# One inference step of a two-path encoder on eight cores: weights moved past 128 stationary tokens, split in two, and one recurrent chunk with a carried state

## The edit

Each core now has 128 tokens in every stage after the stream (before 160 and 76), in chunks of 128: the stream is four chunks, and the last one is the core's own. Seven of the cores overlap by 64 tokens; the eighth has the first 64 prompt tokens and the 64 sample tokens. Activations are the stationary side (128 x 128), and weights move in rows of 512. Of the 196 weight blocks of the path that runs, 152 are split and take three products for every 128 inputs by 512 outputs; only the 22 blocks of the second half of each FFN's up projection stay plain, with the weights stationary and 128 tokens moving. The recurrence uses one chunk of 128 queries with a state computed from the three chunks before it. The ring has 13 blocks, four split blocks are held. Activations are turned by transposes between stages, and norms are sums along a row. Queries now stand between the keys and the values, so that the value projection is issued while the attention's elementwise part runs. Both paths of the program are rewritten in this way.

```diff
-W = 160
-OWN, NQ = 74, 76
-RUNS = (("A", LAST), ("B", 0)) + tuple(("A", w) for w in WINDOWS) + (("B", 1),)
-NRAW, NSP, AHEAD = 12, 3, 2
+CH = 4
+LAST = CH - 1
+FAST = (("A", LAST), ("K", LAST), ("Q", 0), ("V", LAST), ("B", 0))
+NRAW, NSP = 13, 4
...
+def ffn_items():
...
+    a0, a1 = a(0), a(1)
+    seq = a0[:2] + [("X",)] + a1[:2] + a0[2:] + a1[2:] + v(0, (0, 1))
+    for j in range(1, FG):
+        if j + 1 < FG:
+            seq += a(j + 1) + v(j, (j + 1,))
+        else:
+            seq += v(j)
+        seq += d(j - 1)
+    return seq + d(FG - 1)
...
+def stage_blocks(kind):
+
+    ffn = [i for i in FSEQ if i[0] in "avd"]
+    if kind == "A":
+        return ([("wk", g) for g in range(4)] + [("wq", g) for g in range(4)] + [("wv", c, g) for c, g in BY_COLUMN]
+                + [("wo", c, g) for c, g in BY_COLUMN] + [("out", c, g) for c, g in IN_HALVES] + ffn)
+    if kind == "K":
+        return [("ka", c, g) for c, g in IN_HALVES]
+    if kind == "Q":
+        return [("qb", c, g) for c, g in BY_COLUMN]
+    if kind == "V":
+        return [("va", c, g) for c, g in BY_COLUMN]
+    return [("ob", c, g) for c, g in IN_HALVES] + ffn
+
+
+def plain(name):
+
+    return name[0] == "v"
...
-            def window_block(b, out, src, width, n, first=True, last=True, k0=0, wait=None):
-
-                ready(b)
-                for k in range(n):
-                    if wait is not None:
-                        wait(k0 + k)
-                    ins = mm(out[:, 0:width], wraw[:, b % NRAW, k * P:(k + 1) * P], src[:, k0 + k, 0:width],
-                             start=(first and k == 0), stop=(last and k == n - 1))
-                ins.then_inc(out_full if last else w_used, 1)
+            def split_block(b, k0, nk, width, outs, wait=None, end=KT - 1):
+
+                ready(b)
+                s = SPLIT[b] % NSP
+                for kk in range(nk):
+                    k = k0 + kk
+                    if wait is not None:
+                        wait(k)
+                    hi, lo = whi[:, s, cut(kk, width)], wlo[:, s, cut(kk, width)]
+                    for out, x_hi, x_lo in outs:
+                        mm(out, x_hi(k), hi, start=(k == 0), stop=False)
+                        mm(out, x_hi(k), lo, start=False, stop=False)
+                        ins = mm(out, x_lo(k), hi, start=False, stop=(k == end))
+                        if k == end:
+                            ins.then_inc(out_full, 1)
+                if k != end:
+                    ins.then_inc(w_used, 1)
...
+                    elif what == "v":
+                        f = at[0]
+                        j, i = divmod(f, 4)
+                        if i == 0:
+                            out["v"] = take(USE[r, "v", j])
+                        ready(b)
+                        for k in range(KT):
+                            ins = mm(out["v"][:, cut(i, P)], wraw[:, b % NRAW, cut(k, P)], xf[:, k, :], start=(k == 0),
+                                     stop=(k == KT - 1))
...
-                    window_block(b0 + OFF_Q + i, take(USE[r, "q", i]), xn, W, KT)
-                def output_gate(h):
-                    window_block(b0 + OFF_O + h, take(USE[r, "o", h]), xn, W, KT)
+                def output_gate(c):
+                    b = b0 + 16 + 4 * c
+                    out = take(USE[r, "o", c])
+                    for g in range(4):
+                        if b + g in SPLIT:
+                            split_block(b + g, 2 * g, 2, HALF, [(out, *own)])
...
+                for i in range(PAIRS):
+                    out = take(USE[r, "num", i])
+                    copied(pe, USE[r, "s", i // 2])
+                    for e in range(2):
+                        h = 2 * i + e
+                        mm(out[:, cut(e, VW)], sdec[:, h, :], vtok[:, w, h, :], start=True, stop=False)
+                        ins = mm(out[:, cut(e, VW)], qwf[:, i, e, :], state[:, i, :], start=False, stop=True)
+                    ins.then_inc(out_full, 1)
...
+            def prep(b, most=None):
+                for s in made.due(b, most):
+                    c = SPLIT_BLOCKS[s]
+                    dve.wait_ge(w_high, s + 1)
+                    v.tensor_tensor(wlo[:, s % NSP, :], wraw[:, c % NRAW, :], fb(whi[:, s % NSP, :]), ALU.subtract
+                                    ).then_inc(w_split, 1)
```

More of the change, by code:

```diff
@@ L75, with group @@
 LN_EXP = "natural_log_exp_and_others"
[L78 to L97, removed]
+def group(j):
+    return 4 * j, min(4, FT - 4 * j)
@@ L100, in plan, with __init__, add, gate_steps @@
+def plain(name):
+    return name[0] == "v"
+class Order:
+    def __init__(self):
+        self.at, self.total = {}, {}
+    def add(self, kind, key, n):
+        self.at[kind, key] = self.total.get(kind, 0)
+        self.total[kind] = self.at[kind, key] + n
+def gate_steps(r, w):
+    return 6 + (w > 0), 11 + (r == 0)
 def plan():
-    block, first, use, where, turns, release, fill = 0, {}, {}, [], [0] * BANKS, [], {}
+    order = Order()
+    first, blocks, use, where, turns, release, fill = {}, [], {}, [], [0] * BANKS, [], {}
@@ L104, in plan @@
     inside, nxt, held = 0, 0, ()
-    for r, (kind, ws) in enumerate(RUNS):
-        first[r] = block
+    for r, (kind, w) in enumerate(RUNS):
+        first[r] = len(blocks)
+        blocks += [(kind, w, name) for name in stage_blocks(kind)]
         def new(*name, full=True):
@@ new lines, in halves, with ffn @@
+        def halves(what, between=None, before_last=None):
+            new(what, 0, full=False)
+            goes_on(2)
+            new(what, 1, full=False)
+            goes_on(2)
+            if between:
+                between()
+            goes_on()
+            ends(what, 0)
+            goes_on()
+            if before_last:
+                before_last()
+            ends(what, 1)
+        def ffn():
+            nonlocal held
+            order.add("norm", (r, "x"), 1)
+            order.add("xs", (r, "x"), 2)
+            order.add("ffn", r, 1)
+            for what, *at in FSEQ:
+                if what == "X":
+                    new("xT", 1)
+                elif what == "T":
+                    new("T", at[0])
+                elif what == "a":
+                    j, g = at
+                    if g == 0:
+                        new("a", j, full=False)
+                    if g == len(a_blocks(j)) - 1:
+                        ends("a", j)
+                    else:
+                        goes_on()
+                elif what == "v":
+                    f0, n = group(at[0] // 4)
+                    if at[0] == f0:
+                        new("v", at[0] // 4, full=False)
+                    if at[0] == f0 + n - 1:
+                        ends("v", at[0] // 4)
+                    else:
+                        goes_on()
+                else:
+                    if at[0] == 0:
+                        held = (new("y", 0, full=False), new("y", 1, full=False))
+                    if at[0] == FT - 1:
+                        filled("y", 0)
+                        ends("y", 1)
+                    else:
+                        goes_on()
+            held = ()
@@ new lines, in plan @@
+        if kind == "A":
+            order.add("a", r, 1)
+            order.add("xs", (r, "in"), KT * (1 + (w > 0)))
+            order.add("ga", r, gate_steps(r, w)[0])
+            order.add("gd", r, gate_steps(r, w)[1])
+            order.add("xs", (r, "h"), 2)
+            for t in range(w + 1):
+                new("kc", t, full=False)
+            goes_on(3)
+            for t in range(w):
+                filled("kc", t)
+            ends("kc", w)
+            new("gates")
+            new("qc", full=False)
+            goes_on(3)
+            ends("qc")
+            held = tuple(new("vc", 0, t, full=False) for t in range(w + 1))
+            goes_on()
+            new("rrow")
+            goes_on()
+            new("qT")
+            goes_on()
+            new("kTm")
+            for t in range(w):
+                filled("vc", 0, t)
+            ends("vc", 0, w)
+            held = ()
+            held = tuple(new("vc", 1, t, full=False) for t in range(w + 1))
+            goes_on(2)
+            new("cols"), new("gb", 0), new("gb", 1)
+            goes_on()
+            new("s", 0), new("s", 1)
+            for t in range(w):
+                filled("vc", 1, t)
+            ends("vc", 1, w)
+            held = ()
+            new("qwT")
+            if w:
+                for i in range(PAIRS):
+                    new("st", i)
+            new("o", 0, full=False)
+            goes_on(3)
+            ends("o", 0)
+            for i in range(PAIRS):
+                new("num", i)
+            new("o", 1, full=False)
+            goes_on(3)
+            ends("o", 1)
+            if r == 0:
+                for i in range(PAIRS):
+                    new("state", i)
+            new("hT", 0)
+            halves("out", lambda: new("hT", 1), lambda: new("xT", 0))
+            ffn()
+        elif kind == "K":
```

(177 more changed lines are left out.)

2348 lines of the change are left out of this document (1219 added, 1129 removed).

## The computation

```python
proj = rmsnorm(x, g_norm) @ w_in                      # (1024 -> 512 q, 512 k, 1024 v, 1024 o, 16 gates)
h, c, n, m = mlstm_scan(q, k, v, li, lf, c0, n0, m0)  # 8 heads, 64 x 128 state, decays from the gates
h = h * lax.rsqrt(jnp.mean(h * h, axis=-1, keepdims=True) + NORM_EPS)
x = x + (h.reshape(B, T, D_MODEL) * g_out * jax.nn.sigmoid(o)) @ w_out

def conv_ffn(x, g_norm, w_up, w_conv, b_conv, w_down, prev):   # twice; D_FF = 2816
    u = rmsnorm(x, g_norm) @ w_up
    a, val = u[..., :D_FF], u[..., D_FF:]
    ext = jnp.concatenate([prev, a], axis=1)
    acc = b_conv + sum(w_conv[i] * ext[:, i:i + T] for i in range(3))
    return (jax.nn.gelu(acc) * val) @ w_down, ext[:, -2:]

kv = rmsnorm(x, g_kv_norm) @ w_kv                     # shared K and V, after the first FFN
q = rmsnorm(x, g_mix_norm[1]) @ w_sb_q
a = jnp.exp(log_beta + log_keep_after)                # stick-breaking weights, strictly causal
x = x + (a @ v) @ w_sb_o                              # then the second FFN and a final rmsnorm
```

## The kernel as it stood

| | before |
|---|---|
| median of 3 runs | 564.67 us (564.63 to 566.61) |
| span of the profiled execution | 562.7 us on the slowest core (559.2 to 562.7 us over the 8) |
| TensorE matmul busy | 529.3 us, 94% |
| TensorE weight load busy (overlaps the matmuls) | 484.0 us, 86% |
| VectorE / ScalarE / GpSimd busy | 197.6 / 148.9 / 62.6 us |
| moved by DMA | 111.55 MB, mean 198 GB/s |
| mean granted TensorE clock | 0.934 to 0.938 of full speed over the cores |
| chain of waits that ended last | TensorE 83%, issue 8%, DMA 4% |

### Its profile

How to read it: one execution, slowest core, us unless ns; L and a number is a source line. 1 busy time by engine, 2 the same in 40 slices (tenths; PEclk the granted TensorE clock), 3 DMA queues, 4 the chain that set the end, 5 groups by cost and what they waited for, 6 DMA issues and landing times.

```text
span 562.7 us, 8592 instructions; the slowest of 8 cores (559.2 to 562.7 us)
## 1 busy us (share of the span) xinstructions
PE 529.3 (94%) x3452; PEld 484.0 (86%) x3452; DVE 197.6 (35%) x548; ACT 148.9 (26%) x301; POOL 62.6 (11%) x126
## 2 busy tenths in 40 slices
PE   3999999769999999999999999997999999999992
PEld 1587889559999999999999999995699998998881
DVE  5674111032641334443310012324100355445453
ACT  4742302036742400010001031004011333333332
POOL 2501002032300311111100000010000110111110
PEclk9999999969999999999999999998555699999998
DMA  8994322943206898787777777789034489999911
GB/s 230 343 295 122 106 75 29 156 166 126 76 1 177 227 335 243 251 238 246 214 237 237 249 246 227 218 202 277 5 112 132 151 288 317 326 315 325 318 59 34
DMA packets 32944, 111.55 MB, mean 198 GB/s; under 512 B 3900, under 2 KB 5244, under 8 KB 32896
## 3 DMA queue, kind: packets, MB, share of 16 engines
q1 hardware_dynamic: 31184, 106.18, 60.9%
q0 software_dynamic: 1712, 4.73, 4.4%
HBM read 109.62 MB, written 1.28 MB: 197 GB/s over the span
## 4 chain that ended last, share of the span: by engine, by line
PE 83%; issue 8%; DMA 4%; ACT 2%; DVE 1%; POOL 1%; SPq 0%; ACTq 0%; DVEq 0%; POOLq 0%
PE banks L615 59%; DMA wint<-gate_winter 3%; PE banks L589 3%; PE banks L629 2%; PE banks L630 2%; PE banks L631 2%; PE banks L896 2%; PE banks L898 2%; PE banks L897 2%; PE banks L724 2%; PE banks L857 1%; PE banks L747 1%; PE banks L700 1%; PE banks L849 1%; DMA par<-in_par 1%
## 5 line engine op out<-in xcount | busy, mean ns | idle before, releaser
L615 PE MATMUL banks<-xn,wraw 128*128 128x160 f32 x1152 | 160.0, 301 | 0.0
L615 PEld LDWEIGHTS banks<-xn,wraw 128*128 128x128 f32 x1152 | 159.2, 192 | 1.0 <-issue 0.4
L615 PEld LDWEIGHTS banks<-xq,wraw 128*128 128x128 f32 x832 | 97.6, 195 | 2.4
L615 PE MATMUL banks<-xq,wraw 128*128 128x76 f32 x832 | 97.1, 277 | 0.0
L1183 DVE TENSOR_TENSOR wlo<-wraw,whi 128x1024 fp32r<-128x1024 f32 x34 | 44.3, 1305 | 70.0 <-ACT whi L942 69.9
L615 PE MATMUL banks<-hf,wraw 128*128 128x160 f32 x352 | 48.8, 299 | 0.0
L615 PEld LDWEIGHTS banks<-hf,wraw 128*128 128x128 f32 x352 | 48.1, 190 | 0.0
L942 ACT ACTIVATE whi<-wraw 128x1024 fp32r<-128x1024 f32 x34 | 35.7, 1054 | 34.0 <-PE banks L662 15.6
L1195 DVE TENSOR_TENSOR x<-banks,x 128x160 f32<-128x160 f32 (+1 forms) x24 | 7.1, 296 | 92.8 <-PE banks L615 92.8
L972 ACT ACTIVATE gel<-acc,par 128x160 f32<-128x160 f32 x22 | 9.4, 428 | 82.0 <-DVE acc L1251 82.0
L615 PE MATMUL banks<-ah,wraw 128*128 128x76 f32 x128 | 28.6, 421 | 0.0
(11 more groups left out here) (224 smaller groups left out, 630.1 us busy)
## 6 DMA issues: line engine op xcount, KB each, us to landing
wraw<-in_up SPq DMA_DIRECT2D x88, 512.0 KB, 5.0
wraw<-in_down SPq DMA_DIRECT2D x38, 512.0 KB, 5.4
wraw<-in_wv SPq DMA_DIRECT2D x8, 512.0 KB, 14.8
wraw<-in_wo SPq DMA_DIRECT2D x8, 512.0 KB, 3.7
wraw<-in_wout SPq DMA_DIRECT2D x8, 512.0 KB, 14.0
wraw<-in_wva SPq DMA_DIRECT2D x8, 512.0 KB, 4.6
wraw<-in_wka SPq DMA_DIRECT2D x8, 512.0 KB, 4.6
wraw<-in_wqb SPq DMA_DIRECT2D x8, 512.0 KB, 4.7
```

The costliest lines, as they stand in the source:

```text
L615: ins = mm(out[:, 0:width], wraw[:, b % NRAW, k * P:(k + 1) * P], src[:, k0 + k, 0:width], start=(first and k == 0), stop=(last and k == n ...
```

## Measured

Run time went down by 13.8%.

| | before | after |
|---|---|---|
| median of 7 runs | 565.32 us (564.63 to 566.61) | 499.14 us (486.67 to 502.83) |
| ratio (see below) | | 0.8624, 95% interval 0.8606 to 0.8643: 487.5 us |
| predicted | | 443 us, range 418 to 480 us |

The kernel became 78 us faster, 44 us less than predicted.

A forecast was written before the change was run, and what follows sets the result against it. The prediction took TensorE to bound the kernel, with the weight queue equally close in the FFNs. It summed 383 us of TensorE work, 20 and 25 us of gaps and 15 us of half clock to 443 us, range 418 to 480 us.

The forecast's parts named there:

- 0.227 us for a split product: Price of one split product of 512 columns, taken from the stream; about 1152 of them give 262 us.
- 0.23 us for a plain one of 128 tokens: Price put between 0.221 and 0.271 us; 352 plain products give 81 us.
- each FFN would take about 107 us: In each FFN, 66 blocks need 107 us of transfer against about 105 us of TensorE; little waits there.
- 383 us of products: TensorE's whole work: 262 us split products, 81 us plain ones, 40 us transposes, attention and recurrence.
- 45 us of waits: Gaps where TensorE waits: 20 us at start and tail, 25 us at recurrent norm, stage turns and attention.
- The other engines stay below: VectorE has 198 us of low parts plus about 100 of its own; weight blocks and inputs take 335 us.
- late splits: Side case outside the sum: splits that arrive late would add some 20 to 30 us, not more.
- The clock term: The new gaps can bring back the granted clock of 0.50 seen after the attention; put at 15 us.
- The rest of TensorE's work: Transposes, attention and the recurrence, estimated at 40 us of TensorE.
- The strongest way to end slower: Gaps hold the clock at 0.50 for half the products: 383 becomes 575 us, total about 620; slower had chance 0.02.

## Afterwards

### Why the kernel became faster, and why the prediction was 44 us too low

**The cause of the gain.** The kernel went from 565.3 to 487.5 us (ratio 0.862). The main cause is not the split weights. Two things stand ahead of them: the narrower window of the first FFN, worth 25 us there, and a half clock that the kernel before ran at through its second output projection, worth 16 us there. Three stages carry the gain.

- *First FFN, 146.0 to 112.1 us.* Plain products of 160 tokens cost 0.271 us, of 128 tokens 0.223 us, and the stage has 528 of them. With the kernel before changed in nothing but this width, the program took 536.9 us, 27.5 us less, and this FFN about 121 us. Splitting weights, with all else that changed, adds the last 9 us there: split products worth 264 of 512 columns at 0.2325 us stand for 352 plain ones at 0.223 us, 17 us less work by these prices. Most of the missing 8 us are the 4.4 us in which TensorE stood idle in this stage and some 3 us lost in its 6.8 us at half clock.
- *Second output projection, 33.9 to 16.8 us.* This is the clock. In the kernel before, TensorE waited 2.2, 1.1 and 1.1 us in the attention. From behind the first of these to the start of the second FFN it ran at a granted clock of 0.50 (1.2 of 2.4 GHz) for 54.6 us, of which it was busy for 52.3. With 17 products of constants in those three waits the unchanged rest of that kernel took 539.4 us, 25 us less, and this stage 17.6 us, near the 16.8 of the kernel after. Of the other 9 us, 7 came in the attention ahead of it. In the kernel after, each stretch at half clock before the tail ended within 6.9 us, and this stage runs at 1.00. The Trainium skill, page "TensorE: Matmul & The Clock Gate", section "HAM oscillation — how this bites in real kernels", describes waits between bursts of products that throw the clock back each time. The trace agrees on the fall, here 1.3 us behind the end of the wait of 2.2 us. The long stay at half while TensorE was busy is what the trace of the kernel before shows, and its absence with the waits filled.
- *Recurrent layer up to its output, 167.9 to 140.8 us.* One chunk of 128 queries with a state stands for 160 queries against all 512 keys, and queries and gate are split products, and the window is narrower here too. No run parts these; 27 us is the stage's difference in the two traces.

The width alone and the three waits alone are worth 27.5 and 25 us in the kernel before, together two thirds of the 78 us; whether they would add up in one kernel was not tried. Splitting also the shared values and the whole output gate costs: with those 16 blocks plain again the kernel after took 484.2 us (0.8561 against 0.8624), 4 us less.

**What the prediction had right.** It took 0.227 us for a split product (0.2325 measured) and 0.23 us for a plain one of 128 tokens (0.223), and said that each FFN would take about 107 us, near the limit of both TensorE and the weight queue. They took 112.1 and 108.5 us. With half of the FFN weights' bytes the FFNs kept their length (112 and 108 us), so TensorE comes first; with one of the three split products left out in the FFNs, 41 us of work, only 13 us came back, and with this and half of the bytes 25 us, so the queue stands right behind it and something else, not isolated, behind the queue.

**Where it failed.** The sum was 383 us of products, 45 us of waits and 15 us of clock. On one core of the kernel after, with a span of 483.5 us:

- *"The other engines stay below"* is the step that broke. The prediction compared totals, about 300 us of VectorE with 383 us of TensorE, and kept late splits out of the sum as a side case of 20 to 30 us. VectorE and ScalarE are indeed busy for only 60% and 58% of the span. But at each handover the sum of squares, the roots and table loads, the turned activations and the next weights' splits queue on the same two engines in program order. At the first FFN's entry a weight's high and low part (0.96 and 1.23 us) ran ahead of the norm's gain, the high and the low part of the activations (0.61, 0.64 and 0.70 us), and TensorE waited 3.0 us. TensorE's idle time was 66.6 us: 24 us at start and end, near the 20 us of the forecast, and 43 us between, where 25 us were put. With half of each weight block split, and every product kept, the kernel took 471.8 us, 15 us less, and TensorE idled for 55 us instead of 67: this is the largest single piece of the miss that a run shows. The run does not tell what the waits that were left come from.
- *The clock term was too small.* At the measured prices the products come to about 393 us at full clock (257 us for 1104 split ones, 78 us for 352 plain ones, about 57 us for the rest, an estimate from the timeline), and TensorE was busy for 416.9 us. For 39 us of this the clock was 0.50, and at full clock about half would do: some 20 us are half clock, not 15, and 4 us stay unassigned. Products of constants in 14 places where TensorE waited gave 477.5 us, 9 us less, with the clock at 0.98 instead of 0.95.
- *The rest of TensorE's work* (transposes, attention, recurrence) was put at 40 us and came to about 57 us, in which are 48 split products of 256 columns that the prediction had counted among its 1152 as full ones. The counted products came out 8 us below the forecast, so about 10 us are left.

Together 10 us of work, 22 us of waits, 5 us of clock, 4 us unassigned, and 4 us from the span of this core to the time of the program: the 44 us. The strongest way to end slower, half clock for half of all products, did not come.

The Trainium skill, page "Perfetto Trace Analysis", section "Identifying the Most-Contended Engine", warns that the busy time of matmuls is a poor measure of how near TensorE is to its limit. This case agrees, for another reason than the overlap of products that the page gives: before, the output projection shows 33.9 of 33.9 us busy and was done in 17.6 us once the clock was full. The weight loads, whose busy share the page takes for a better measure, were busy for all of the 33.9 us too.

### What to carry to other kernels

Read the granted clock beside the busy share before changing a stage: a stage that is 100% busy at 0.50 is worth a trial with the wait in front of it filled, and 17 products of constants were worth a third of this rewrite. Undo the cheap parts of a large change one at a time: here the narrower window, not the split weights, carried the first FFN. And where helper engines prepare both the weights and the activations, price each handover by the queue of instructions in front of the one that TensorE needs, not by the engines' totals.

### What the runs showed of the hardware that was not expected

- In the kernel before, a wait of 2.2 us was followed by 54.6 us at half clock with TensorE busy for 52.3 us, mostly on products of 76 columns; the waits of 1.1 us came after the fall. In the kernel after, on core 5, waits of 1.9 to 5.0 us were followed by the half clock for a handful of split products only (at the entry of the output projection ten records, 140.8 to 145 us), and waits of 1.15 and 1.35 us by none. On core 4 the waits of 2.99 and 2.18 us at the entry of the second FFN were followed by none either.
- A wait is not the only thing that stands before a fall. In the kernel after with its waits filled, the clock fell on all eight cores between 88.9 and 91.8 us, during or within 1 us behind 31 short matmul records on 8 partitions; on core 5 TensorE was busy for all of these 3.9 us. What sets off a fall was not isolated further.
- At full clock a plain product costs 0.221 us for 76 columns, 0.223 us for 128 and 0.271 us for 160: below 128 columns narrowing gave nothing.
